# Four split slots and seven raw slots for the expert stage's weight ring

**Profile.** How to read it: one execution, slowest core, us unless ns; L and a number is a source line. 1 busy time by engine, 2 the same in 40 slices (tenths; PEclk the granted TensorE clock), 3 DMA queues, 4 the chain that set the end, 5 groups by cost and what they waited for, 6 DMA issues and landing times.

```text
span 1451.3 us, 18488 instructions
## 1 busy us (share of the span) xinstructions
PE 1399.9 (96%) x6701; PEld 1132.5 (78%) x6701; DVE 1161.0 (80%) x951; ACT 973.4 (67%) x887; POOL 53.0 (4%) x45
## 2 busy tenths in 40 slices
PE   9999999999999999999999899999899999999996
PEld 8888788888888777777777777777777777777775
DVE  7464455555697788999889899889889998999996
ACT  5444444343466657887778788778778878887885
POOL 1000000000000130000000000000000000000000
PEclk9999999999999999999999999999999999999998
DMA  9744545554454059999999999999999999999992
GB/s 385 286 172 160 176 150 211 190 189 159 175 203 175 1 201 378 406 401 401 401 385 409 362 396 401 402 397 393 383 388 394 398 413 373 421 422 421 408 394 114
DMA packets 64495, 453.25 MB, mean 312 GB/s; under 512 B 7168, under 2 KB 7296, under 8 KB 11040
## 3 DMA queue, kind: packets, MB, share of 16 engines
q1 hardware_dynamic: 61456, 440.86, 77.5%
q0 software_dynamic: 2816, 11.18, 2.0%
q10 hardware_dynamic: 144, 0.09, 0.0%
HBM read 445.55 MB, written 6.55 MB: 312 GB/s over the span
## 4 chain that ended last, share of the span: by engine, by line
PE 60%; DVE 22%; ACT 8%; issue 8%; DMA 2%; POOL 0%; ACTq 0%; DVEq 0%; SPq 0%
DVE w_lo L1229 18%; PE psum L1828 16%; PE psum L1830 15%; PE psum L1829 15%; ACT w_hi L853 8%; PE psum L2246 3%; PE psum L2193 2%; PE psum L2194 2%; DMA raw<-in_moe_w_down 1%; PE psum L1874 1%; PE psum L1876 1%; PE psum L1875 1%; DVE actB_lo L1609 1%; PE psum L1884 1%; PE psum L1906 0%
## 5 line engine op out<-in xcount | busy, mean ns | idle before, releaser
L1229 DVE TENSOR_TENSOR w_lo<-raw,w_hi 128x2048 fp32r<-128x2048 f32 (+1 forms) x420 | 945.8, 2274 | 197.5 <-ACT w_hi L853 192.9
L853 ACT CAST w_hi<-raw 128x2048 fp32r<-128x2048 f32 (+1 forms) x420 | 793.3, 1901 | 260.2 <-PE psum L1830 229.0
L1828 PE MATMUL psum<-w_hi,actA_hi 128*128 128x512 f32 (+1 forms) x864 | 345.2, 400 | 22.8 <-DVE w_lo L1229 19.0
L1829 PE MATMUL psum<-w_lo,actA_hi 128*128 128x512 f32 (+1 forms) x864 | 334.6, 387 | 0.0
L1830 PE MATMUL psum<-w_hi,actA_lo 128*128 128x512 f32 (+1 forms) x864 | 334.1, 387 | 0.0
L1828 PEld LDWEIGHTS psum<-w_hi,actA_hi 128*128 128x128 f32 x864 | 162.8, 188 | 85.6 <-DVE w_lo L1229 52.5
L1830 PEld LDWEIGHTS psum<-w_hi,actA_lo 128*128 128x128 f32 x864 | 162.8, 188 | 34.1
L2193 PE MATMUL psum<-w_hi,actB_hi 128*128 128x512 f32 x448 | 180.3, 403 | 8.5 <-issue 7.2
L1829 PEld LDWEIGHTS psum<-w_lo,actA_hi 128*128 128x128 f32 x864 | 163.1, 189 | 29.5
L2194 PE MATMUL psum<-w_lo,actB_hi 128*128 128x512 f32 x448 | 176.2, 393 | 0.0
L1828 PE MATMUL psum<-w_hi,actB_hi 128*128 128x512 f32 x408 | 165.5, 406 | 0.6 <-DVE w_lo L1229 0.3
(11 more groups left out here) (241 smaller groups left out, 1011.1 us busy)
## 6 DMA issues: line engine op xcount, KB each, us to landing
raw<-in_moe_w_gate SPq DMA_DIRECT2D x112, 1024.0 KB, 7.8
raw<-in_moe_w_up SPq DMA_DIRECT2D x112, 1024.0 KB, 7.9
raw<-in_moe_w_down SPq DMA_DIRECT2D x112, 1024.0 KB, 7.7
raw<-in_ret_w_in SPq DMA_DIRECT2D x22, 1024.0 KB, 10.8
raw<-in_ffn_w_gate SPq DMA_DIRECT2D x11, 1024.0 KB, 4.7
raw<-in_ffn_w_up SPq DMA_DIRECT2D x11, 1024.0 KB, 4.7
raw<-in_ffn_w_down SPq DMA_DIRECT2D x10, 1024.0 KB, 4.7
raw<-in_ret_w_out SPq DMA_DIRECT2D x8, 1024.0 KB, 4.7
```

What stands on the lines that cost most here:

```text
L853: nc.scalar.copy(w_hi[:, u % SPLIT_SLOTS, 0:size], raw[:, u % RAW_SLOTS, 0:size]).then_inc(sem["hi_ready"], 1)
L1229: nc.vector.tensor_tensor(w_lo[:, slot, 0:size], raw[:, u % RAW_SLOTS, 0:size], as_f32(w_hi[:, slot, 0:size]), ALU.subtract).then_inc(sem[ ...
L1828: nc.tensor.matmul(dst, l_hi[:, k, cols], r_hi[:, kk, rcols], start=first, stop=False)
L1829: nc.tensor.matmul(dst, l_hi[:, k, cols], r_lo[:, kk, rcols], start=False, stop=False)
```

**Old kernel.**

| | before |
|---|---|
| median of 3 runs | 1456.51 us |
| profiled execution: time / span | 1453.18 / 1451.3 us |
| TensorE busy | 1399.9 us (96%) |
| DVE busy | 1161.0 us (80%) |
| ACT busy | 973.4 us (67%) |
| high part, 1 unit (ACT), x420 | 1901 ns mean |
| low part, 1 unit (DVE), x420 | 2274 ns mean |
| expert unit, issue to landing | 7.7 to 7.9 us median |

**Computes.**

```python
def swiglu(h, w_gate, w_up, w_down):
    return (jax.nn.silu(h @ w_gate) * (h @ w_up)) @ w_down

def moe_swiglu(h, w_router, w_gate, w_up, w_down):
    logits = (t @ w_router).astype(jnp.float32)
    top_vals, top_idx = lax.top_k(logits, TOP_K)
    top_w = jax.nn.softmax(top_vals, axis=-1)
    gates = jnp.sum(jax.nn.one_hot(top_idx, N_EXPERTS) * top_w[..., None], axis=1)
    out = jnp.zeros_like(t)
    for e in range(N_EXPERTS):
        out = out + swiglu(t, w_gate[e], w_up[e], w_down[e]) * gates[:, e:e + 1]
    return out.reshape(B, S, D)
```

**Patch.** Expert units use seven raw and four split slots; dense units keep six and three. The seventh raw slot lies in the area `work` that the attention used, the fourth high part at the end of `work`, the fourth low part over `gains`; smaller tiles move to make room, and the last gain gets a tile of its own. ACT and DVE split three units ahead of their other tasks in the expert stage instead of two.

```diff
 RAW_SLOTS = 6
 SPLIT_SLOTS = 3
-START_SPLIT = 3
+EXPERT_RAW = 7
+EXPERT_SPLIT = 4
 AHEAD = SPLIT_SLOTS - 1
+EXPERT_AHEAD = EXPERT_SPLIT - 1
...
+    def slot_of(u, dense, expert):
+        return u % dense if u < n_dense else (u - n_dense) % expert
+
+    def slot_before(u, dense, expert):
+
+        return u - expert if u - n_dense >= dense else u - dense
+
+    def raw_loads(u):
+
+        if u < n_dense:
+            return u // RAW_SLOTS + 1
+        turn, slot = divmod(u - n_dense, EXPERT_RAW)
+        return turn + 1 + (n_dense // RAW_SLOTS if slot < RAW_SLOTS else 0)
...
         gains = sb("gains", [P, 2, D])
+        w_lo_last = nc.alloc_sbuf_tensor_at("w_lo_last", [P, UNIT], F32R, offset=nc.sbuf_base - 4 * UNIT)
+        final_gain = sb("final_gain", [P, D])
         const = sb("const", [P, CONST_WIDTH])
         work = sb("work", [P, 10496])
+        w_hi_last = nc.alloc_sbuf_tensor_at("w_hi_last", [P, UNIT], F32R, offset=nc.sbuf_base - 4 * UNIT)
...
+        raw_at = [raw[:, r, :] for r in range(RAW_SLOTS)] + [work[:, 6400:6400 + UNIT]]
+        hi_at = [w_hi[:, r, :] for r in range(SPLIT_SLOTS)] + [w_hi_last[:, :]]
+        lo_at = [w_lo[:, r, :] for r in range(SPLIT_SLOTS)] + [w_lo_last[:, :]]
...
-        y_back = area(6144, TILES, 2, D)
-        h_rows, out_rows = area(0, TILES, D), area(6144, TILES, D)
+        y_back = area(0, TILES, 2, D)
+        h_rows, out_rows = area(0, TILES, D), area(0, TILES, D)
...
+            def slot_free(u):
+                if u == n_dense + RAW_SLOTS:
+                    sp.wait_ge(sem["pe_done"], w.pe("o_turn", 1, 0))
+                elif u >= RAW_SLOTS:
+                    sp.wait_ge(sem["lo_ready"], w.at("lo_ready", slot_before(u, RAW_SLOTS, EXPERT_RAW) + 1))
...
                     if u >= SPLIT_SLOTS:
-                        act.wait_ge(sem["pe_done"], w.at("pe_done", unit_done(u - SPLIT_SLOTS)))
-                    nc.scalar.copy(w_hi[:, u % SPLIT_SLOTS, 0:size], raw[:, u % RAW_SLOTS, 0:size]
-                                   ).then_inc(sem["hi_ready"], 1)
+                        act.wait_ge(sem["pe_done"], w.at("pe_done", unit_done(slot_before(u, SPLIT_SLOTS, EXPERT_SPLIT))))
+                    nc.scalar.copy(hi_of(u)[:, 0:size], raw_of(u)[:, 0:size]).then_inc(sem["hi_ready"], 1)
...
-                hi_through(min(gates + AHEAD, limit))
+                hi_through(min(gates + EXPERT_AHEAD, limit))
...
-                lo_through(min(gates + 3 + AHEAD, limit))
+                lo_through(min(gates + 3 + EXPERT_AHEAD, limit))
                 long_product(at, n)
...
+            dve.wait_ge(sem["y_done"], 16 * 4)
             for n in range(2):
-                used = expert_step("first", n, None, used, first_loop_unit + AHEAD)
+                used = expert_step("first", n, None, used, first_loop_unit + EXPERT_AHEAD)
```

More of the change, by code:

```diff
@@ L500, in stream @@
     last_units = len(order.last_units)
-    assert ITEM_UNITS % RAW_SLOTS == 0 and ITEM_UNITS % SPLIT_SLOTS == 0
+    assert ITEM_UNITS % EXPERT_RAW == 0 and ITEM_UNITS % EXPERT_SPLIT == 0
+    assert n_dense % RAW_SLOTS == 0 and n_dense % SPLIT_SLOTS == 0
+    def slot_of(u, dense, expert):
[7 more added lines that the diff above has]
+        return turn + 1 + (n_dense // RAW_SLOTS if slot < RAW_SLOTS else 0)
     PER_ITEM = {"pe_done": pe_per_item, "hi_ready": ITEM_UNITS, "lo_ready": ITEM_UNITS,
@@ L509, in stream @@
                 "cur": 2, "choose": 4, "cur_rest": 2}
-    PER_ITEM["raw_in"] = 16 * (ITEM_UNITS // RAW_SLOTS)
+    PER_ITEM["raw_in"] = 16 * (ITEM_UNITS // EXPERT_RAW)
     with ExitStack() as ctx:
@@ L545, in stream @@
         for name in (["pe_done", "hi_ready", "lo_ready", "x_in0", "x_in1", "ident_in", "const_in", "small_in", "out_done"]
-                     + [f"raw_in{r}" for r in range(RAW_SLOTS)] + ["gain_in0", "gain_in1"]
+                     + [f"raw_in{r}" for r in range(EXPERT_RAW)] + ["gain_in0", "gain_in1"]
                      + ["table_in", "zeroed", "sum_sq", "final_sq", "var", "rstd", "h_rows", "normed", "hn_scaled", "norm_hi", "norm_lo", "x_sum", "dve_step",
@@ L560, in stream @@
             sem[name] = ctx.enter_context(nc.semaphore(name))
-        sem["raw_in"] = [sem[f"raw_in{r}"] for r in range(RAW_SLOTS)]
+        sem["raw_in"] = [sem[f"raw_in{r}"] for r in range(EXPERT_RAW)]
         sem["gain_in"] = [sem["gain_in0"], sem["gain_in1"]]
@@ L602, in area, with raw_of, hi_of, lo_of @@
             return v
+        raw_at = [raw[:, r, :] for r in range(RAW_SLOTS)] + [work[:, 6400:6400 + UNIT]]
+        hi_at = [w_hi[:, r, :] for r in range(SPLIT_SLOTS)] + [w_hi_last[:, :]]
+        lo_at = [w_lo[:, r, :] for r in range(SPLIT_SLOTS)] + [w_lo_last[:, :]]
+        def raw_of(u):
+            return raw_at[slot_of(u, RAW_SLOTS, EXPERT_RAW)]
+        def hi_of(u):
+            return hi_at[slot_of(u, SPLIT_SLOTS, EXPERT_SPLIT)]
+        def lo_of(u):
+            return lo_at[slot_of(u, SPLIT_SLOTS, EXPERT_SPLIT)]
         def chunks(t, n=SEQ):
@@ L645, in stream @@
         gate_hi = actA_lo[:, D + BLK + 8 * TILES:D + BLK + 16 * TILES].rearrange("p (t e) -> p t e", t=TILES)
-        e_route, e_cur = area(5376, 10, COLUMNS), area(5632, 2, TILES)
-        e_weight, e_slots = area(5640, 2), area(5648, 2, 4)
+        e_route, e_cur = area(5888, 10, COLUMNS), area(6048, 2, TILES)
+        e_weight, e_slots = area(6056, 2), area(6064, 2, 4)
         e_gates, e_gate_rest, e_rows, e_tokens = (e_route[:, 2:10, :].rearrange("p (t c) n -> p t c n", c=4)[:, :, c, :] for c in range(4))
         e_pick, e_pick_short = area(3072, TILES, P), area(4096, TILES, SHORT)
-        by_rank, by_both = area(6144, N_EXPERTS, N_EXPERTS), area(6208, TILES, N_EXPERTS, N_EXPERTS)
-        rank_key, rank, rank_rest, ranked_ids = area(6336, N_EXPERTS), area(6344, N_EXPERTS), area(6352, N_EXPERTS), area(6360, N_EXPERTS)
-        place_ranked, gate_ranked, second_ranked = (area(6368 + 16 * n, TILES, N_EXPERTS) for n in range(3))
+        by_rank, by_both = area(5376, N_EXPERTS, N_EXPERTS), area(5440, TILES, N_EXPERTS, N_EXPERTS)
+        rank_key, rank, rank_rest, ranked_ids = area(5568, N_EXPERTS), area(5576, N_EXPERTS), area(5584, N_EXPERTS), area(5592, N_EXPERTS)
+        place_ranked, gate_ranked, second_ranked = (area(5600 + 16 * n, TILES, N_EXPERTS) for n in range(3))
         e_in = [area(n * D, D) for n in range(2)]
         e_out = [area(2048 + n * D, D) for n in range(2)]
-        y_back = area(6144, TILES, 2, D)
-        h_rows, out_rows = area(0, TILES, D), area(6144, TILES, D)
+        y_back = area(0, TILES, 2, D)
+        h_rows, out_rows = area(0, TILES, D), area(0, TILES, D)
         short_gate, short_up = c_("ret_cos", 0, BLK), c_("ret_cos", BLK, BLK)
         short_sil, short_hid = c_("ret_cos", 2 * BLK, BLK // 2), c_("ret_cos", 2 * BLK + BLK // 2, BLK // 2)
-        short_half = gains[0:SHORT, 0, :]
+        short_half = [c_("ret_cos", 3 * BLK, BLK)[0:SHORT, :], area(5376, BLK)[0:SHORT, :]]
         xe_hi, xe_lo = actA_hi[:, 0:D], actA_lo[:, 0:D]
@@ L690, in _ @@
             w = Count()
+            def slot_free(u):
[3 more added lines that the diff above has]
+                    sp.wait_ge(sem["lo_ready"], w.at("lo_ready", slot_before(u, RAW_SLOTS, EXPERT_RAW) + 1))
             def load(u, src, kk, n, waited=False):
[L692 to L695, removed]
+                if not waited:
+                    slot_free(u)
+                sp.dma_start(raw_of(u)[:, 0:kk * n], src).then_inc(sem["raw_in"][slot_of(u, RAW_SLOTS, EXPERT_RAW)], 16)
             def load_expert(u, kind, expert, s, half, new):
@@ L699, in load_expert @@
                 if new:
-                    sp.wait_ge(sem["lo_ready"], w.at("lo_ready", u - RAW_SLOTS + 1))
+                    slot_free(u)
                     sp.sem_inc(sem["expert_asked"], 1)
@@ L768, in load_gain @@
             def load_gain(n):
-                pool.dma_start(gains[:, n, :], gain_rows[n].to_broadcast([P, D])).then_inc(sem["gain_in"][n], 16)
+                pool.dma_start((gains[:, 0, :], final_gain[:, :])[n], gain_rows[n].to_broadcast([P, D])).then_inc(sem["gain_in"][n], 16)
             def root(name):
@@ L849, in hi_through @@
                     size = dense_sources[u][1] * dense_sources[u][2] if u < n_dense else UNIT
-                    act.wait_ge(sem["raw_in"][u % RAW_SLOTS], w.at("raw_in", 16 * (u // RAW_SLOTS + 1)))
+                    act.wait_ge(sem["raw_in"][slot_of(u, RAW_SLOTS, EXPERT_RAW)], w.at("raw_in", 16 * raw_loads(u)))
                     if u >= SPLIT_SLOTS:
-                        act.wait_ge(sem["pe_done"], w.at("pe_done", unit_done(u - SPLIT_SLOTS)))
-                    nc.scalar.copy(w_hi[:, u % SPLIT_SLOTS, 0:size], raw[:, u % RAW_SLOTS, 0:size]
-                                   ).then_inc(sem["hi_ready"], 1)
+                        act.wait_ge(sem["pe_done"], w.at("pe_done", unit_done(slot_before(u, SPLIT_SLOTS, EXPERT_SPLIT))))
```

(69 more changed lines are left out.)

**Outcome.** Run time went down by 3.4%.

With the change the kernel takes 1405.05 us (median of 4 runs, 1403.77 to 1406.15) against 1455.26 us (median of 4 runs) for the kernel before on the same chip: a ratio of 0.9657, 95% interval 0.9639 to 0.9674, or 50 us less. The range of the prediction ended at 1434 us.

A forecast was written before the change was run, and what follows sets the result against it. TensorE was taken to set the expert stage's pace, with at most about 2.3% to win there. Two thirds of 18.7 us of waits for low parts gave 1456.5 - 12.5 = 1444 us, 8 in 10 between 1434 and 1453.

The forecast's parts named there:

- the loop of ACT's copy, DVE's subtraction and the freed split slot: Expert stage: ACT waits 85.7 us for split slots, DVE 57.0 us for ACT, TensorE 15.1 and 3.6 us for low parts.
- the ceiling: Expert stage: TensorE busy 29.3 of 30 us in undisturbed windows, so at most about 2.3% can be won there.
- 15.1 + 3.6 us: TensorE's waits for DVE's low part, 18.7 us, nearly all expected to go; two thirds, 12.5 us, taken as gain.
- The time of two units: Expert stage: copy plus subtraction 4.2 us against two TensorE units, some 5.3 us; four split slots give three, about 8 us.
- the other tasks keep their places: ACT and DVE in the expert stage: each unit's copy still waits for the same matmul as before.
- The named way to lose: DMA at share 1.00 is the real limit; deeper prefetch disturbs gathers and stores, about 1462 us; slower given 0.05.
- the wait put down to issue: Returns of the loop: 7.2 us in two waits, which more slots do not touch.

**Why the prediction was right in its mechanism and wrong in its size.**

**The main cause.** TensorE stalled because low parts of the weights came too late, and the fourth split slot, with ACT and DVE splitting three units ahead instead of two before their other tasks, ended those stalls. The weight loads had waited 70.9 us for low parts in 131 stalls, and wait 10.2 us after; the kernel went from 1455.26 to 1405.05 us. With six raw slots kept, the fourth split slot and the new order alone gave 1411.0 us, against 1454.0 us with seven raw slots, all the moved tiles and the old split ring and order.

**Where it was right.** It forecast faster, by fewer waits of TensorE for low parts, and named the loop of ACT's copy, DVE's subtraction and the freed split slot. It did not take the loads for the limit before, and they were not: with half the bytes per expert load the old kernel still took 1449.4 us.

**The step that failed: the ceiling.** The prediction took TensorE's 29.3 busy us of 30 to mean that at most 2.3% could be won, and summed the waits as the matmul row shows them, 15.1 + 3.6 us, of which it took 12.5 us. Both numbers come from matmul records whose ends are modelled: back to back, one starts every 0.23 us but is drawn 0.39 us long, so the first 0.16 us of each stall look busy, and so does the slow restart behind it. The same stalls stood in the trace of before as 70.9 us of idle weight loads. One of them, 0.79 us there, cost 0.63 us by the starts of the matmuls and showed as 0.36 us of idle matmul time. If each stall costs its weight-load idle less 0.16 us, the 131 stalls cost 70.9 - 21 = 50 us before and 10.2 - 2 = 8 us after, an estimate of 42 us for this term alone; the prediction had 12.5. The matmul starts of the whole stage bear it out: at 127 of the stalls before, the weight loads were idle for 67.8 us in all and the matmuls started 48.5 us late, 0.15 us less per stall.

The Trainium skill says in "Perfetto Trace Analysis", section "Identifying the Most-Contended Engine", that matmul busy time is no good measure of how near TensorE is to its roofline, and that MFU (the matmul FLOPs done, as a share of what the peak rate would do) and the busy share of the weight loads should be read instead. The traces agree on the busy times: in 30 us windows matmul busy time rose from 29.29 to 30.00 us, 2.4%, while weight-load busy time rose from 23.13 to 25.08 us, 8%, and the matmuls from 135 to 145, 7%.

**The time of two units.** The prediction reckoned 5.3 us of TensorE work for two units, 12 matmuls each, against 4.2 us for copy and subtraction. Only units of the long expert have 12 matmuls (2.7 us at 0.23 us each). Those of the short expert have 8, 1.8 us, as the timeline around a stall shows. A long and a short unit together are 4.5 us, so almost nothing was left for any other task of ACT or DVE in between, and two short ones, 3.6 us, are less than the 4.2 us. This is why the stalls were so many: in the trace of before, 24 of the 26 long units that follow two short ones waited for their low part, and only 3 of the 27 units that follow two long ones.

**Slot and order.** The prediction credited the slot and said that the other tasks keep their places. That holds only because the slots and the units split ahead both went up by one: the last copy before a task is now that of one unit later, and waits for the same unit of TensorE as before. With seven raw slots, four split slots and the old order the kernel took 1450.4 us, with the new order and three slots 1446.8 us, with both 1405.05 us. The two single effects, some 4 and 8 us, make up a quarter of the 50. Without the order ACT waited 177 us at tasks whose matmuls were not done, with a split slot free; without the slot it waited 168 us for a slot. With the order alone the weight loads' waits for low parts fell to 46 us, from 65 us; why they fell stays open.

**The loads.** The named way to lose was that the DMA, at share 1.00 with 400 GB/s, was the real limit. It was not: with half the bytes per expert load the share fell to 0.60 and the matmuls of the old kernel came no faster. The same section of the Trainium skill says that occupancy misleads for the 16 DMA engines and that HBM utilization should be read instead. The traces agree that the share misleads, with 1.00 at 394 GB/s and 1.01 at 422. The loads matter now. From 560 to 1373 us the kernel after moves 419 GB/s, ACT waits some 36 us for loads, and with half the bytes it takes 1391.3 us, so they cost it about 14 us. That is where the seventh raw slot has its 6 us (1411.0 us with six, where ACT waits 51 us for loads, against 1405.05 us); beside three split slots and the old order it was worth nothing.

**What stayed.** As expected, the wait put down to issue at a return of the loop is still there, 4.1 us in one wait after the change.

**What to carry to other kernels.**

Read TensorE's headroom from the waits of the weight loads and from the starts of matmuls, not from matmul busy time: in the expert stage 97% busy (830.2 of 860 us) hid a loss of about 5%, for the same matmuls took 813 us after. When a ring between in-order engines gets one more slot, check that the program order lets them fill it before they stop at a task that waits; slot and order were worth 4 and 8 us singly and some 50 together. A ring further upstream is worth deepening only once the wait has moved there.

**What the runs showed of the hardware that was not expected.**

A DMA share of 1.00 did not mark the top of the rate: it stood at 1.00 with 394 GB/s and about three loads under way (an estimate from the rate and the 7.8 us from issue to landing), and at 1.01 with 420 to 422 GB/s in most windows of the kernel after, whose loads took about 11.5 us to land. With four split slots and six raw slots they landed in 9.7 us at 418 GB/s, so the seventh slot added 2 us of landing time and hardly any rate. In no window read in these runs was it much above 422 GB/s:

```profile
560.00:590.00 30.00, 30.00 (x144) 1.00 1.02 425
```

This is the highest of the 30 us windows, TensorE alone in the kernel after, with granted clock, share and GB/s at the end; single slices of 20 us reach 426 GB/s.
